# Spreading recurrent gates with a single stacked pass, and rotary angles made in steps

### Which function is being tuned?

```python
def mlstm_scan(q, k, v, i_pre, f_pre):
    logf = jax.nn.log_sigmoid(f_pre)
    ...
        bcum = jnp.cumsum(ft, axis=-1)
        dmat = bcum[..., :, None] - bcum[..., None, :] + it[..., None, :]
        ...
        m_t = jnp.maximum(inter, jnp.max(dmat, axis=-1))
        w_intra = jnp.exp(dmat - m_t[..., None])
        ...
        h_out = num / jnp.maximum(jnp.abs(den), jnp.exp(-m_t))[..., None]

def conv_ffn(v, w_up, conv_w, conv_b, w_down):
    up = v @ w_up
    a, lin = jnp.split(up, 2, axis=-1)
    ...
    return (jax.nn.gelu(a) * lin) @ w_down

def mla_mixer(c_q, c_kv, k_rope, positions, ...):
    ...
    inv_freq = ROPE_THETA ** (-jnp.arange(0, QK_ROPE, 2, dtype=jnp.float32) / QK_ROPE)
    ang = positions.astype(jnp.float32)[..., None] * inv_freq
    cos, sin = jnp.cos(ang), jnp.sin(ang)
```

### Which lines change?

Gates: the selection matrix becomes fp32r and holds the same 64 rows twice, one above the other. The high parts of `gm` and `ge` are written by ScalarE into rows 0 to 63 of the free tiles `Hh[3]` and `Hl[3]`, the low parts by VectorE into rows 64 to 127. One fp32r pass over 128 rows takes the place of a 32-bit matmul over 64 rows. The matrix is loaded into `merged` first and rounded once by ScalarE.

Angles: what VectorE did in one block after tile 8 of layer 1 is spread over the tiles 8 to 14; ScalarE's sines move from tile 9 to tile 16.

```diff
-                sel = c("select", HQ)[:, (2 * h + d) * P:(2 * h + d + 1) * P]
-                pe.wait_ge(s_dve, at("V", "gm", i))
+                sel = g.select[:, (2 * h + d) * P:(2 * h + d + 1) * P]
+                pe.wait_ge(s_dve, at("V", "gml", i))
                 take(NUM[d], s_dve, "V", "nmb", i, h, d)
-                nc.tensor.matmul(bank[NUM[d]][:, :], sel, w(25)[0:HQ, :], start=True, stop=True).then_inc(
+                nc.tensor.matmul(bank[NUM[d]][:, :], sel, tile(g.Hh, 3), start=True, stop=True).then_inc(
                     s_pe, T("nmb", i, h, d))
-                pe.wait_ge(s_act, at("C", "ge", i))
+                pe.wait_ge(s_dve, at("V", "gel", i))
                 take(DEN[d], s_dve, "V", "emb", i, h, d)
-                nc.tensor.matmul(bank[DEN[d]][:, :], sel, w(26)[0:HQ, :], start=True, stop=True).then_inc(
+                nc.tensor.matmul(bank[DEN[d]][:, :], sel, tile(g.Hl, 3), start=True, stop=True).then_inc(
...
-                if i == 1 and t == 9:
+                if i == 1 and t == 16:
                     for a, name in ((4, "sin"), (3, "cos")):
...
+            if p == 1 and i == 0:
+                act.wait_ge(g.landed["select"], 48)
+                nc.scalar.activation(g.select[:, :], g.merged[:, 6 * S:6 * S + 8 * P], ACT.Copy).then_inc(
+                    s_act, C("select"))
...
+        act.wait_ge(s_used, g.product(i, "branch0", KD - 1).done)
+        act.wait_ge(s_dve, at("V", "gm", i))
+        nc.scalar.activation(tile(g.Hh, 3)[0:HQ, :], gm, ACT.Copy).then_inc(s_act, C("gmh", i))
+        nc.scalar.activation(tile(g.Hl, 3)[0:HQ, :], ge, ACT.Copy).then_inc(s_act, C("geh", i))
         beat(i, "M", 0)
...
-                if i == 1 and t == 8:
-                    rotary_angles()
+                if i == 1 and 8 <= t < 15:
+                    rotary_angles(t - 8)
...
+        if step == 0:
+            dve.wait_ge(g.landed["table2"], 16 * 8)
+            nc.vector.tensor_copy(ang, posi).then_inc(s_dve, V())
+            settle()
+            nc.vector.tensor_scalar(ang, ang, c("inv_freq"), None, ALU.mult).then_inc(s_dve, V())
+            return
+        which, part = divmod(step - 1, 3)
+        out, quarter = ((sin, 0.0), (cos, 0.25))[which]
+        settle()
+        if part == 0:
             nc.vector.tensor_scalar(rnd, ang, float(1.0 / two_pi), quarter, ALU.mult, ALU.add).then_inc(s_dve, V())
             settle()
             nc.vector.tensor_scalar(rnd, rnd, big, None, ALU.add).then_inc(s_dve, V())
+        elif part == 1:
+            nc.vector.tensor_scalar(rnd, rnd, -big, None, ALU.add).then_inc(s_dve, V())
             settle()
...
+            nc.vector.scalar_tensor_tensor(out, rnd, -parts[0], ang, ALU.mult, ALU.add).then_inc(s_dve, V())
+        else:
+            for q in parts[1:]:
+                nc.vector.scalar_tensor_tensor(out, rnd, -q, out, ALU.mult, ALU.add).then_inc(s_dve, V())
+                settle()
             if quarter:
+                nc.vector.tensor_scalar(out, out, float(np.pi / 2), None, ALU.add).then_inc(s_dve, V())
                 settle()
...
             nc.vector.tensor_scalar(out, out, 3.1415925, -3.1415925, ALU.min, ALU.max).then_inc(
                 s_dve, V("angle", "cos" if quarter else "sin"))
...
+    def gates_low(i):
+
+        gm, ge = g.gate_tiles()[6:8]
+        for name, raw, both in (("gm", gm, tile(g.Hh, 3)), ("ge", ge, tile(g.Hl, 3))):
+            dve.wait_ge(s_act, at("C", name + "h", i))
+            nc.vector.tensor_tensor(both[HQ:P, :], raw, both[0:HQ, :].bitcast(F32), ALU.subtract).then_inc(
+                s_dve, V(name + "l", i))
...
+        gates_low(i)
         beat(i, "M", 0)
...
-    nc.scalar.dma_start(g.const[:, sel:eps], A["const"][:, sel:eps]).then_inc(landed["select"], 16)
+    for rows in (slice(0, HQ), slice(HQ, P)):
+        nc.scalar.dma_start(m[rows, 6 * S:6 * S + n], A["const"][0:HQ, sel:sel + n]).then_inc(landed["select"], 16)
+    nc.scalar.dma_start(g.const[:, sel:eps - n], A["const"][:, sel + n:eps]).then_inc(landed["select"], 16)
```

More of the change, by code:

```diff
@@ L274, in __init__ @@
         self.merged = sb("merged", KD * S)
-        self.const = sb("const", NCONST)
+        self.const, self.select = sb("const", NCONST - 8 * P), sb("select", 8 * P, F32R)
         self.table = sb("table", 7 * S)
@@ L310, in c @@
         a, n = CONST[name]
+        a -= 8 * P if a > CONST["select"][0] else 0
         return self.const[part:part + rows, a:a + n]
@@ L748, in layer1 @@
         beat(i, "M", 0)
-        pe.wait_ge(g.landed["select"], 16)
+        pe.wait_ge(s_act, at("C", "select"))
         for h in range(4):
@@ L1550, in beat, with rotary_angles @@
         follow(i, g.new[("B", i, *name)])
-    def rotary_angles():
+    def rotary_angles(step):
         posi, ang, rnd = w(22).bitcast(I32), w(23), w(24)
         sin, cos = g.table[:, 4 * S:5 * S], g.table[:, 3 * S:4 * S]
[L1556 to L1560, removed]
         two_pi = 2.0 * np.pi
@@ L1567, in rotary_angles @@
         big = 12582912.0
-        for out, quarter in ((sin, 0.0), (cos, 0.25)):
+        if step == 0:
[8 more added lines that the diff above has]
+        if part == 0:
             nc.vector.tensor_scalar(rnd, ang, float(1.0 / two_pi), quarter, ALU.mult, ALU.add).then_inc(s_dve, V())
@@ L1571, in rotary_angles @@
             nc.vector.tensor_scalar(rnd, rnd, big, None, ALU.add).then_inc(s_dve, V())
+        elif part == 1:
+            nc.vector.tensor_scalar(rnd, rnd, -big, None, ALU.add).then_inc(s_dve, V())
             settle()
-            nc.vector.tensor_scalar(rnd, rnd, -big, None, ALU.add).then_inc(s_dve, V())
-            src = ang
-            for q in parts:
+            nc.vector.scalar_tensor_tensor(out, rnd, -parts[0], ang, ALU.mult, ALU.add).then_inc(s_dve, V())
+        else:
+            for q in parts[1:]:
+                nc.vector.scalar_tensor_tensor(out, rnd, -q, out, ALU.mult, ALU.add).then_inc(s_dve, V())
                 settle()
-                nc.vector.scalar_tensor_tensor(out, rnd, -q, src, ALU.mult, ALU.add).then_inc(s_dve, V())
-                src = out
             if quarter:
+                nc.vector.tensor_scalar(out, out, float(np.pi / 2), None, ALU.add).then_inc(s_dve, V())
                 settle()
-                nc.vector.tensor_scalar(out, out, float(np.pi / 2), None, ALU.add).then_inc(s_dve, V())
-            settle()
             nc.vector.tensor_scalar(out, out, 3.1415925, -3.1415925, ALU.min, ALU.max).then_inc(
@@ L1674, in lambda_whole @@
     def lambda_whole(i):
-        li = CONST["lam_init"][0] + i
-        rest = CONST["lam_rest"][0] + i
         dve.wait_ge(s_act, at("C", "lam", i))
@@ L1680, in lambda_whole @@
         settle()
-        nc.vector.tensor_tensor(small[:, 45:46], small[:, 45:46], g.const[:, li:li + 1], ALU.subtract).then_inc(
+        nc.vector.tensor_tensor(small[:, 45:46], small[:, 45:46], c("lam_init")[:, i:i + 1], ALU.subtract).then_inc(
             s_dve, V())
-        nc.vector.tensor_tensor(small[:, 47:48], g.v1(i, "diff"), g.const[:, rest:rest + 1], ALU.mult).then_inc(
+        nc.vector.tensor_tensor(small[:, 47:48], g.v1(i, "diff"), c("lam_rest")[:, i:i + 1], ALU.mult).then_inc(
             s_dve, V())
@@ L1842, in layer1 @@
         if i == 0:
-            dve.wait_ge(g.landed["select"], 16)
+            dve.wait_ge(g.landed["select"], 48)
         straight(i, chains["k"])
@@ L2170, in first_loads @@
     nc.scalar.dma_start(g.const[:, 0:sel], A["const"][:, 0:sel]).then_inc(landed["const"], 16)
-    nc.scalar.dma_start(g.const[:, eps:NCONST], A["const"][:, eps:NCONST]).then_inc(landed["const"], 16)
+    nc.scalar.dma_start(g.const[:, eps - n:NCONST - n], A["const"][:, eps:NCONST]).then_inc(landed["const"], 16)
     nc.scalar.dma_start(m[0:NB, 3 * S:3 * S + L2], A["onehot2"]).then_inc(landed["spread2"], 16)
     nc.scalar.dma_start(m[0:NB, 4 * S:4 * S + 6 * P], A["rb2"]).then_inc(landed["spread2"], 16)
-    nc.scalar.dma_start(g.const[:, sel:eps], A["const"][:, sel:eps]).then_inc(landed["select"], 16)
+    for rows in (slice(0, HQ), slice(HQ, P)):
+        nc.scalar.dma_start(m[rows, 6 * S:6 * S + n], A["const"][0:HQ, sel:sel + n]).then_inc(landed["select"], 16)
+    nc.scalar.dma_start(g.const[:, sel:eps - n], A["const"][:, sel + n:eps]).then_inc(landed["select"], 16)
     extras_of(g, nc.scalar, 0)
```

### What does the profiler show before the change?

The page is one execution under the profiler, slowest core; times in us unless marked ns, Lnnn a source line. Parts: engine busy times, 40 slices in busy tenths (PEclk is TensorE's granted clock), DMA queues, the critical chain, the costliest instruction groups (busy, mean ns, idle before and its releaser), DMA issues.

```text
span 3544.6 us, 39131 instructions
## 1 busy us (share of the span) xinstructions
PE 3401.7 (96%) x14364; PEld 2569.0 (72%) x14364; DVE 1465.4 (41%) x2796; ACT 1360.1 (38%) x2605; POOL 1348.4 (38%) x1052
## 2 busy tenths in 40 slices
PE   8899999999999989999999989988899999899999
PEld 4666776787887756777677778765588887568887
DVE  4443556444324444256643342347422123742211
ACT  2343335533223344233544322356432235643222
POOL 2223333344444422333344534433154443325444
PEclk9999999999999999999999999999999999999999
DMA  4121212233333211122123322321133332013333
GB/s 152 57 72 60 63 62 66 69 96 113 99 95 96 77 51 54 63 66 66 58 82 112 110 77 96 95 69 34 36 110 100 99 98 78 30 48 108 97 99 101
DMA packets 154722, 284.69 MB, mean 80 GB/s; under 512 B 17952, under 2 KB 20289, under 8 KB 154404
## 3 DMA queue, kind: packets, MB, share of 16 engines
q1 hardware_dynamic: 153204, 279.81, 25.1%
q10 hardware_dynamic: 1328, 2.39, 0.2%
HBM read 276.76 MB, written 5.37 MB: 80 GB/s over the span
## 4 chain that ended last, share of the span: by engine, by line
PE 84%; DVE 8%; ACT 4%; issue 2%; POOL 2%; DMA 1%; ACTq 0%; POOLq 0%; DVEq 0%
PE bank L543 24%; PE bank L545 23%; PE bank L544 23%; PE bank L601 3%; DVE work L1439 2%; PE bank L610 2%; POOL wl L2031 2%; ACT wh L979 1%; DVE work L1390 1%; PE bank L575 1%; PE bank L776 1%; PE bank L790 1%; PE bank L788 1%; PE bank L910 1%; PE bank L737 1%
## 5 line engine op out<-in xcount | busy, mean ns | idle before, releaser
L2031 POOL TENSOR_TENSOR wl<-raw,wh 128x512 fp32r<-128x512 f32 x1012 | 1317.5, 1315 | 2181.1 <-ACT wh L979 1935.4
L543 PE MATMUL bank<-Uh,wh 128*128 128x512 f32 x2720 | 1137.0, 418 | 37.6 <-POOL wl L2031 19.3
L545 PE MATMUL bank<-Uh,wl 128*128 128x512 f32 x2720 | 1069.2, 393 | 0.0
L544 PE MATMUL bank<-Ul,wh 128*128 128x512 f32 x2720 | 1067.6, 393 | 0.0
L979 ACT ACTIVATE wh<-raw 128x512 fp32r<-128x512 f32 x1012 | 602.9, 621 | 670.1 <-PE bank L545 650.2
L543 PEld LDWEIGHTS bank<-Uh,wh 128*128 128x128 f32 x2720 | 515.7, 190 | 231.0 <-issue 104.6
L544 PEld LDWEIGHTS bank<-Ul,wh 128*128 128x128 f32 x2720 | 516.6, 190 | 121.8 <-issue 20.5
L545 PEld LDWEIGHTS bank<-Uh,wl 128*128 128x128 f32 x2720 | 515.2, 189 | 112.7
L1390 DVE TENSOR_TENSOR work<-bank,rs 128x512 f32<-128x512 f32 x308 | 212.7, 691 | 887.6 <-PE bank L545 849.3
L543 PE MATMUL bank<-Hh,wh 128*128 128x512 f32 x1258 | 508.6, 404 | 6.0 <-DVE small L1622 1.9
L545 PE MATMUL bank<-Hh,wl 128*128 128x512 f32 x1258 | 491.9, 391 | 0.0
(11 more groups left out here) (217 smaller groups left out, 2765.6 us busy)
## 6 DMA issues: line engine op xcount, KB each, us to landing
raw<-in_units SPq DMA_DIRECT2D x1012, 256.0 KB, 2.9
xT<-in_xT SPq DMA_DIRECT2D x8, 256.0 KB, 9.6
scratch<-work SPq DMA_DIRECT2D x1, 2048.0 KB, 14.0
out<-xT SPq DMA_DIRECT2D x8, 256.0 KB, 2.5
table<-scratch SPq DMA_DIRECT2D x4, 448.0 KB, 4.9
scratch<-table SPq DMA_DIRECT2D x1, 1152.0 KB, 5.4
const<-in_const ACTq DMA_DIRECT2D x1, 1024.0 KB, 10.7
work<-in_dft SPq DMA_DIRECT2D x2, 512.0 KB
```

The source lines that it names most:

```text
L543: nc.tensor.matmul(out, H, xh, start=k == 0, stop=False)
L544: nc.tensor.matmul(out, H, xl, start=False, stop=False)
L545: mm = nc.tensor.matmul(out, L, xh, start=False, stop=k == x.kt - 1)
L2031: nc.gpsimd.tensor_tensor(g.wl[:, a:a + PK * P], g.raw[:, a:a + PK * P], g.wh[:, a:a + PK * P].bitcast(F32), ALU.subtract).then_inc(g.s_lo, 1)
```

### How fast was the old version?

| | before |
|---|---|
| median of 3 runs (lowest, highest) | 3545.54 us (3544.19, 3548.60) |
| profiled execution: time, span | 3545.85 us, 3544.6 us |
| granted TensorE clock, mean | 0.985 of full speed |
| TensorE busy | 3401.7 us, 96% |
| VectorE, ScalarE, GpSimd busy | 1465.4, 1360.1, 1348.4 us |
| TensorE in the chain that ended last | 84% |
| TensorE waits for a weight's low part (L543 on L2031) | 20.6 us in 44 waits, longest 8.5 |
| TensorE waits at L761 for ScalarE's bank copies (L1239) | 7.1 us in 4 waits |
| start to start of ScalarE's bank copies (L1238, L1239) | 0.48 us |

### Faster or slower?

Change in run time: -0.39%.

The changed kernel takes 3531.65 us (median of 8 runs, 3530.76 to 3538.10) against 3545.12 us before (8 runs, 3544.14 to 3548.60): 13.5 us less, a ratio of 0.9961 with a 95% interval of 0.9953 to 0.9970. The forecast was 3523 us, range 3517 to 3531. The profiled execution took 3531.92 us, with a span of 3530.6 us; the mean granted clock is 0.985, as before.

What follows compares the result with a forecast made beforehand. The matrix engine was taken to bound the kernel, busy 96% of the span. Gates' selections 16 us plus angles 7 us made 23 us, giving about 3523 us, range 3517 to 3531.

Steps and rivals of the forecast that it cites:

- 16 from the selections: Spreading of the gates: 32 selection matmuls, 20.2 us saved, less 2 us and 2.4 us of waits, leaves about 16 us.
- 7 from the angles: Layer 1, VectorE's angle block cut into seven pieces: 8.5 us of TensorE standing ends, 1.5 us given back, leaves 7 us.
- the stall at the angles: VectorE's block from 2073.7 to 2084.8 us: convolution, gelu and weight split queue behind it, TensorE stands 8.5 us.
- the first head of each layer: Low parts from two new VectorE operations behind an eviction ending just then: 1.2 us lost per layer, 2.4 us in all.
- A selection: Each of 32 selection matmuls, starting 0.86 us apart, was to run at a product pass's 0.23 us, saving 0.63 us.
- heads 1 to 3: Later head starts: at four of six the third selection waits about 0.5 us for ScalarE's bank copies, 2 us lost.
- The steps: VectorE's angle block cut into seven pieces of 1.2 to 2.3 us, each fitting about into 2.6 us idle before an eviction.
- the sine: ScalarE's sine with its table load, about 2.5 us, meets a supply that is on time; 1.5 us given back.
- The new copies: Copies of the gates and of the selection matrix, said to lie in idle time of ScalarE; no cost in the sum.
- the loads: Loads of the selection matrix and tables at the start: the prediction doesn't mention them and gives them no term.

### Why was the prediction wrong?

The forecast was 23 us, 16 from the selections and 7 from the angles; the measured gain is 13.5 us. Both gains came about as forecast, by shorter selections and by the end of the stall, and both were smaller, for the path ahead of the first head and the length of VectorE's operations were taken wrongly. The main cause of the outcome: the end of the stall at the angles was worth 11.1 us, of which 6.2 came back in the tiles behind, and the cheaper selections were worth only 6.0 us instead of 16, mostly because at the first head of each layer TensorE waits for the low part of the gates. With the gates' high and low parts made earlier in the attention stage, and nothing else changed, the kernel took 3525.25 us against 3531.65 us, and TensorE gained 11.3 us at the two head starts.

**A selection costs 0.86 us before and 0.23 us after.** Right. In the trace after, the third and fourth selections of a head start 0.24 us apart.

**At the first head of each layer about 1.2 us is lost.** This is the step that failed most. It put the two new VectorE operations behind one eviction and took them to be ready just after it. In fact the chain behind that eviction has a tanh, a weight split and a copy on ScalarE before VectorE's first low part can begin, and that took 1.40 us beside GpSimd's subtraction: TensorE waited 3.5 us, and then ran for a while at half clock, which cost another 1.4 us. Where 1.3 us per layer should have been won at this head, 2.7 us were lost, a difference of about 8 us over both layers and the largest single error of the sum.

**At heads 1 to 3, with 2 us lost in all to new waits for ScalarE's bank copies, about 6.6 us is won per layer.** Right: 7.1 us per layer was measured. The waits for ScalarE's copies grew only from 7.1 to 8.1 us. What was not forecast is a stretch at half clock behind the fourth head of each layer, 1.5 us each, which the trace of the kernel before doesn't have. It is not shown to come of the change: with the old selections and only the angles spread, layer 0 had such a stretch at the same place, of 3.2 us.

**The stall at the angles costs 8.5 us.** Too small. The wait was read rightly, but behind it, from 2089 to 2102 us, the granted clock was 0.72: the blocks up to 2096 us ran at half pace. With the stall goes that, too: 11.1 us.

**The steps fit into idle time, and the sine costs 1.5 us; 7 us are left.** The step's sizes were wrong: I took the lengths of the operations from a block during most of which GpSimd stood still, stopped by that very block. (By those lengths the shortest step is 0.9 us, not 1.2.) Beside a working GpSimd an operation of 0.43 us takes 1.40 us, and a step up to 4.4 us instead of 2.3; the idle time is about 2.6 us. The waits grew to 1.8 us, a stretch at half clock followed, and with the sine's 1.2 us it makes 6.2 us, so that 4.9 us are left. With the steps' arithmetic left out, 4.7 us of it were won back and the sine's wait stayed.

**The new copies lie in idle time, and the loads are not in the sum.** The loads, put at nothing without a reason, cost time. One load became three, two of them of the selection matrix into 64 partitions each, and the first weight pieces share the DMA engines with them; the piece that the first product waits for was split at 39.2 us instead of 36.6, and by 217 us the kernel had lost 2.9 us. With the gates' part alone the loss was 2.7 us; with the angles' part alone the first product was on time; with all three loads issued later it was 5.3 us earlier than in the changed kernel. What in the loads costs the time stays open.

Against these stands one gift: in the attention of layer 3, which the change doesn't touch, the kernel before has a granted clock of 0.90 over 52 us, and the changed one 1.00 over 49. It made 4.3 us. Six variants of the changed kernel, with one part of it alone or with one thing moved or left out, all have the slow stretch. So it is luck as far as is known: it is not shown to be an effect of the change, and what decides it stays open. Without it the changed kernel would be some 9 us faster than before, not 13.5. The windows, before and after:

```profile
3085.00:3137.00 52.00, 42.67 (x153) 22.44 (x152) 28.02 (x116) 29.11 (x73) 2.56 (x2) 0.90 0.04 11
```

```profile
3074.00:3123.00 49.00, 39.38 (x160) 21.08 (x159) 29.28 (x121) 29.93 (x75) 2.56 (x2) 1.00 0.04 12
```

The six terms, from the starts of the same weight block before and after, add up: +2.9 (start) - 6.0 (heads) - 0.2 - 11.1 (stall) + 6.2 (steps, sine) - 5.8 (second block, 4.3 of it clock) = -14.0 us, as between the two spans.

### What carries over to other kernels?

When a cheap new operation feeds TensorE, follow the program's order of every engine in the chain, not only of the last: ScalarE's copies here needed data that was ready long before (made earlier, the first one ran 15 us sooner), but stood behind an eviction, a tanh and a weight split, and 3.5 us of wait ate more than the faster matmuls gave at that place. A length that is read while a neighbour stands still isn't the length beside a working neighbour; look at the other engine's rows at that moment before you schedule by it. A stall of TensorE costs its wait and, behind it, whatever time runs at half clock; read the granted clock of the stretch behind the wait as well.

### What did the runs show that was not expected?

VectorE's single operations took 0.43 us (one tensor, a constant) and 0.69 us (two tensors) with GpSimd idle and 1.40 to 1.48 us and 1.66 to 1.71 us beside its subtraction of 1.3 us; the last operations of a step, after GpSimd had ended, were 0.43 us again.

Stretches at half clock move about. Behind the waits of 8.5 and of 3.5 us the granted clock fell to 0.72 and 0.76; but the waits of 1.9 us at the fourth head have one behind them in the changed kernel and none in the kernel before. With only the angles spread, the instructions up to there are those of the kernel before, and yet a stretch at half clock stood behind the fourth head of layer 0 and took 3.2 us. Where those waits were taken away one came some 66 us later, and one came there too where they had stayed and the gates' parts were made earlier. The time that TensorE spent at half clock in one execution, as the trace's clock record adds up, was 105.8 us before, 102.4 us after, 122.9 us with the gates' part alone and 88.7 us with the angles' part alone; half of that is lost pace at most, so between two kernels of one design it makes up to 17 us. That is as large as the effects judged here. It also shows in the spread: with the gates' part alone ten runs lay between 3530.11 and 3543.28 us. The Trainium skill, page "TensorE: Matmul & The Clock Gate", section "What's actually happening", describes the clock as gated by how busy the engine has been of late; the stretches behind the long waits agree, and no run here tells why the short waits have one at one time and none at another.
